# Delta rule's inverse: one burst of four filler products behind X, and X waiting for the drain of D alone

## The diff under test

The burst ahead of X (`FILL_OM`) is left out except at level 1 and in the decode tile; the burst behind X (`FILL_X`) grows from two products to four. X of a level m > 2 waits for the drain of the previous level's D, where it waited for that of DT; the wait for DT moves behind the fillers, ahead of D.

```diff
-            FILL_OM, FILL_X, FILL_ST, FILL_SA = 2, 2, 2, 1
+            FILL_OM, FILL_X, FILL_ST, FILL_SA = 2, 4, 2, 1
...
                         for li, m in enumerate(levels):
                             last = m == levels[-1]
-                            spare_products(pe, ("om", T, m), FILL_OM, (0, 1))
+                            spare_products(pe, ("om", T, m), FILL_OM if m == 1 or T == 4 else 0, (0, 1))
                             pe.wait_ge(sig["om"], sig.at("om", OM0[T] + li + 1))
...
                             if m > 1:
-                                bk.given(pe, ("X", T, 1) if m == 2 else ("DT", T, m // 2))
+                                bk.given(pe, ("X", T, 1) if m == 2 else ("D", T, m // 2))
...
                             spare_products(pe, ("X", T, m), FILL_X, (0, 1))
                             bk.given(pe, ("X", T, m))
+                            if m > 2:
+                                bk.given(pe, ("DT", T, m // 2))
                             if not last:
```

## The computation

```python
def step(S, inp):
    r_t, k_t, v_t, w_t, kk_t, a_t = inp
    s_kk = jnp.einsum('bhvk,bhk->bhv', S, kk_t)
    S = (S * w_t[:, :, None, :] - s_kk[..., None] * (kk_t * a_t)[:, :, None, :]
         + v_t[..., None] * k_t[:, :, None, :])
    return S, jnp.einsum('bhvk,bhk->bhv', S, r_t)
```

## Baseline

| | us |
|---|---|
| median of 3 runs (lowest, highest) | 2242.02 (2240.73, 2243.05) |
| the profiled execution: its own time | 2241.11 |
| the profiled execution: its span | 2239.3 |
| TensorE busy, whole span | 2194.0 (98%) |
| TensorE busy from 198 to 300 us | 101.95 of 102.00 |
| VectorE busy from 198 to 300 us | 22.66 |
| ScalarE busy from 198 to 300 us | 19.70 |

### One profiled run, no edit

One profiled execution on the slowest core, in us unless ns is written; L12 is line 12 of the kernel. 1 busy time (PEld: TensorE's weight loads), 2 busy tenths in 40 slices (PEclk: granted clock), 3 DMA queues, 4 the chain that ended last, 5 costly groups with the idle time before them and its releaser, 6 DMA issues. The chain is left out here.

```text
span 2239.3 us, 32769 instructions
## 1 busy us (share of the span) xinstructions
PE 2194.0 (98%) x13686; PEld 1627.9 (73%) x13686; DVE 1173.2 (52%) x2031; ACT 432.2 (19%) x919; POOL 115.6 (5%) x208
## 2 busy tenths in 40 slices
PE   7999999999999999999999999999999999999998
PEld 5877775547856888888988777655488478888888
DVE  5652236567466444675256422555765474448643
ACT  2332222021212222100023321221113022220000
POOL 0111101000000000000002112010001000000000
PEclk9999999999999999999999999999999999999999
DMA  7121014253442122222242112143345412223221
GB/s 275 64 76 40 24 42 116 94 179 141 184 165 94 52 99 76 76 76 76 76 134 76 39 41 59 39 124 115 116 150 213 159 62 75 76 78 106 80 76 40
DMA packets 136338, 217.31 MB, mean 97 GB/s; under 512 B 33672, under 2 KB 67776, under 8 KB 136064
## 3 DMA queue, kind: packets, MB, share of 16 engines
q1 hardware_dynamic: 133888, 211.02, 27.7%
q10 hardware_dynamic: 2304, 4.20, 0.5%
HBM read 198.39 MB, written 14.58 MB: 95 GB/s over the span
## 5 line engine op out<-in xcount | busy, mean ns | idle before, releaser
L736 PE MATMUL psum<-xT,ring 128*128 128x256 f32 (+1 forms) x768 | 222.1, 415 | 0.1
L2359 PE MATMUL psum<-tmp 128*128 128x272 f32 x768 | 181.2, 392 | 0.0
L2359 PEld LDWEIGHTS psum<-tmp 128*128 128x128 f32 x768 | 145.9, 190 | 30.1
L736 PEld LDWEIGHTS psum<-xT,ring 128*128 128x128 f32 x768 | 131.3, 189 | 35.2 <-issue 10.2
L686 PE MATMUL psum<-xT,ring 128*128 128x256 f32 (+1 forms) x512 | 120.4, 394 | 5.2 <-ACT big L1910 2.0
L733 PE MATMUL psum<-ring,ext 128*128 128x512 f32 x256 | 122.8, 616 | 0.0
L2451 PE MATMUL psum<-big,ring 128*128 128x256 f32 (+2 forms) x768 | 120.0, 318 | 0.0
L2451 PEld LDWEIGHTS psum<-big,ring 128*128 128x128 f32 x768 | 112.4, 191 | 6.8
L686 PEld LDWEIGHTS psum<-xT,ring 128*128 128x128 f32 x512 | 96.3, 190 | 26.6 <-issue 5.0
L2359 PE MATMUL psum<-xT,ring 128*128 128x272 f32 x448 | 107.4, 393 | 0.3 <-DMA ring<-in_w_up 0.3
L2359 PEld LDWEIGHTS psum<-xT,ring 128*128 128x128 f32 x448 | 85.0, 190 | 18.2 <-DMA ring<-in_w_up 0.8
(11 more groups left out here) (517 smaller groups left out, 3728.4 us busy)
## 6 DMA issues: line engine op xcount, KB each, us to landing
ring<-in_w_down SPq DMA_DIRECT2D x16, 2048.0 KB, 7.7
ring<-in_w_in SPq DMA_DIRECT2D x14, 2048.0 KB, 8.5
ring<-in_w_up SPq DMA_DIRECT2D x14, 2048.0 KB, 8.2
big<-in_cache_mem_k SPq DMA_DIRECT2D x16, 1024.0 KB, 7.5
ring<-in_xa_wk SPq DMA_DIRECT2D x4, 2048.0 KB, 8.4
ring<-in_xa_wv SPq DMA_DIRECT2D x4, 2048.0 KB, 10.3
ring<-in_w_out SPq DMA_DIRECT2D x4, 2048.0 KB, 9.7
ring<-in_xa_wq SPq DMA_DIRECT2D x4, 2048.0 KB, 11.0
```

Of the source, the lines that this page charges most:

```text
L736: ins = pe.matmul(bank[:, :c.stop - c.start], wring[:, n % 2, k, i * P:(i + 1) * P], xTv[:, k, c], start=(k == 0), stop=(k == KC - 1))
L2359: ins = pe.matmul(ps[:, :HT], left[:, k, :], right[:, k, :], start=(k == 0), stop=(k == KH - 1))
```

## Expected

TensorE was taken to bound the kernel where the change acts. Levels 4 to 32 losing 0 to 3 us and level 2 about 3.5 gave 3.5 to 6.5 lost: 2242.0 + 5 = 2247 us, 80% range 2242 to 2252.

## On the chip

Change in run time: +0.52%.

| | before | after |
|---|---|---|
| median (lowest, highest), us | 2241.32 (2239.87, 2243.05), 6 runs | 2256.19 (2253.52, 2256.69), 6 runs |
| the profiled execution, its own time, us | 2241.11 | 2256.60 |
| its span, us | 2239.3 | 2254.8 |

The change makes the kernel slower by 14.9 us; the ratio is 1.0052, 95% interval 1.0033 to 1.0072.

The account below looks back on a forecast made before the run.

Parts of the forecast that it names:

- The inverse: Inverse of the delta rule, levels 2 to 32: gaps ahead of X outweigh merged bursts, 3.5 to 6.5 us lost.
- changes no sum: Decode tile: two products come earlier from the filler list, claimed to leave the forecast's sums unchanged.
- Level 2: Between first and second X: TensorE idles about 0.6 us, saves one bubble; 0.4 to 0.45 lost, about 3.5 in 8 tiles.
- The four levels above: Levels 4 to 32: X waits 0.20 to 0.29 us for D's drain; 0 to 0.1 lost in each of 32.
- The saving: Bursts around X: merging two bursts of two fillers into one of four saves 0.20 to 0.27 us a level.
- The other side: Merged burst saves 0.5 us a level, 40 levels bring 8 us net, 2234 us; faster by over 0.2%: chance 0.08.

## Afterwards

### Why the prediction was wrong

Forecast were 2247 us with 2242 to 2252; measured were 2256.2. The direction was right; the size was off by more than the range, because one step was judged to cost nothing. Counted from the first X to the end, which leaves out a start that varies by itself, the profiled execution grew by 13.2 us (2070.6 to 2083.8). The inverse and the decode tile's two earlier products have about half of this each: without the two products it grew by 6.6 us, with them alone by 6.0.

**The step that failed: that two products come earlier in the decode tile "changes no sum".** It does. Given to the kernel before alone, the two products cost 5.3 us (2248.10 against 2242.83 us), and taken out of the changed kernel alone they bring it from 2256.19 to 2248.84 us. What they change is an order, not an amount of work. Fillers are taken from one list; behind the inverse the list reaches key/value products, eight of which fill half of a key/value block in one bank, and each half has to be copied by ScalarE before the next may begin. Before, each half ended where a burst ended, and the copy of 0.6 us lay under other work. One product further on, each half ends inside a burst, and the next product waits 0.7 to 0.8 us, 8 times; with the break in the burst this is about 0.96 us each, 7.7 us. With the change left whole and one key/value product taken from a burst far behind the inverse, all 8 waits were gone and the time was 2249.68 us, 6.6 us above the kernel before. The Trainium skill, Perfetto Trace Analysis, section Matmuls, says that independent groups should rotate through different PSUM banks so that the evacuation of one overlaps the products of the next; the trace agrees, with 0.69 to 0.78 us lost at each end of a half that has nowhere to rotate to.

These ends are not the whole cost of the two products. Three waits of before (4.8 us) went with the shift of the list, and two stretches of half clock (about 1.7 us each) came. The clock was at half in four stretches in both profiles in which the halves end inside bursts, the changed kernel's and that of the two products alone, and in two stretches in the kernel before and with the decode tile put back; why two more came is open.

**The inverse: right in mechanism, just above the upper edge in size.** Forecast were 3.5 to 6.5 us; the tiles show 0.86 us each, 6.8 in all, and with the decode tile put back alone the whole kernel lost 6.0 us. Level 2 was sized at 0.40 to 0.45 us a tile and has 0.49; its 0.62 us of idle time less a saved break of 0.2 makes 0.42, and the other 0.07 is not explained. The four levels above were sized at 0 to 0.1 us each and have 0.09: VectorE's drain of D releases X 0.14 us after its end, near the top of the 0.06 to 0.15 us that were assumed. The saving was sized rightly: a merged burst of four products of 288 columns takes 2.14 us from start to the next start, two bursts of two took 1.16 and 1.17, so 0.2 us. It is the break at the end of a filler burst that is saved; the wait for D that replaces it is 0.29 us long. The change swaps a small bubble for a slightly larger one, 32 times, and opens a large one at level 2, 8 times.

**The other side**, a merged burst that saves 0.5 us a level, did not happen.

**What the start adds.** 2.3 us of the profiled execution's 15.5 came before any changed instruction: its first 32 records of the projection took 9.60 us instead of 7.14. One and the same program showed both, so this is not the change's. Without it the two parts measured alone nearly add up: from the first X on, 6.6 and 6.0 make 12.6 of 13.2 us. In the medians 6.0 and 5.3 us stand against 14.9, but the median of the kernel before was itself 2241.32 us beside the change and 2242.83 beside these two runs. The last 0.6 us were not settled. Even 13.2 us lie outside the forecast range.

### What to carry to other kernels

When fillers come from one ordered list, a burst changed at one place moves every later burst: count where each accumulation group then ends, and whether its bank's copy still lies under other work, before saying that moved work costs nothing. Merging two filler bursts wins one break (0.2 us here), and it is worth that only if the wait left bare by the vanished burst is shorter; the last drain's end plus its release tells. A length between two fixed marks of the trace (here 36.34 to 37.20 us for a tile) sizes such a change better than the whole time, which clock and start move by more.

### What the runs showed of the hardware that was not expected

The granted clock fell to 0.50 and stayed there while TensorE's records were without a gap: in the kernel with level 2 and the decode tile put back, 6.80 of 6.80 us busy, with small products of 64x4 and few of 512 columns, after a wait of 1.06 us for VectorE. How long it stayed down varied from one execution to the next with the same program, and the kernel before itself ran from 2240.1 to 2256.3 us beside the experiments, with mean clocks from 0.998 down to 0.991.

The start varies too. One and the same program (level 2 put back) ran 13 matmul records from 19 to 25 us in one profile and 25 in another, all of the same product; windows of the two, one after the other (columns as above):

```profile
19.00:25.00 6.00, 5.22 (x13) 4.18 (x13) 4.45 (x6) 0.98 (x3) 0.00 (x0) 1.00 1.08 432
```

```profile
19.00:25.00 6.00, 5.22 (x25) 4.61 (x25) 5.13 (x7) 1.83 (x7) 0.00 (x0) 1.00 1.08 428
```

The kernel before had 25 there and the changed kernel 14, so the 2.27 us at the start need not be the change's. The Trainium skill, TensorE: Matmul & The Clock Gate, section What's actually happening, says that the same kernel starts with a different number of slow matmuls from run to run; the traces agree, by those 12 records. The granted clock of these windows does not show it: it is 1.00 in both.
